# Four gate and query units and the output projection as single fp32 matmuls with raw weights stationary

## What was changed

The units `gC`, `q`, `gB` and `gA` (`across`) and the output projection (`out_block`) are computed as single fp32 matmuls. A raw 128x128 weight block is stationary, and the 128 tokens of the own chunk with the sample's 4 tokens behind them (`W` = 132 columns) move, so the results come out transposed and the sample is no longer multiplied apart for these units. The weights of these units and of the output are no longer cut; their pieces stay in the ring until TensorE has read them. The normed own tokens `x_own` are made ahead of `gC` (one 512 KB load by GpSimd's queue, nine VectorE operations). The transposes of `q` and `gB` go away, the gates are applied after the transposes of the branches, the decay of the retention query moves behind the sum, four stores move from ScalarE's queue to GpSimd's, and sample rows of `k` are multiplied at half-step 30 where they stood at 28. `y` leaves in four parts of 3, 3, 1 and 1 blocks of 132 columns, where it had three of 512, 256 and 256 and one apart for the sample.

```diff
+ACROSS = ("gC", "q", "gB", "gA")
+W_SLOT = (1, 0, 1, None, None, None, None, 1, 2)
...
+W = P + DS
+Y_BLOCKS = ((0, 1, 2), (3, 4, 5), (6,), (7,))
...
-for _i, _hs in enumerate((7, 12, 18, 23, 26, 28, 31)):
-    SAMPLE_AT[_hs] = [(2 + _i, _p) for _p in range(4)]
+for _u, _hs in ((2, 7), (7, 30), (8, 31)):
+    SAMPLE_AT[_hs] = [(_u, _p) for _p in range(4)]
...
-for _u, _hs in ((5, 22), (6, 25), (7, 27), (8, 30)):
-    FEED += [("w", _u, p, _hs + p // 2) for p in range(4)]
+for _u, _hs in ((5, (22,) * 4), (6, (25,) * 4), (7, (27, 27, 28, 29)), (8, (30, 30, 31, 31))):
+    FEED += [("w", _u, p, _hs[p]) for p in range(4)]
 FEED += [("x", 7 + _j, None, 38 + 4 * _j) for _j in range(NCH - 3)]
...
-FEED += [("o", e, None, 58 + e // 2 if e < 8 else 54 + e) for e in range(N_OUT)]
+FEED += [("o", e, None, 60) for e in range(N_OUT)]
...
+UNCUT = [i for i, f in enumerate(FEED) if f[0] == "o" or (f[0] == "w" and UNITS[f[1]] in ACROSS)]
+CUT = [i for i, f in enumerate(FEED) if f[0] not in "ts" and i not in UNCUT]
...
-                    sp.wait_ge(S_["act_cut"], before + 1)
+                    if before not in UNCUT:
+                        sp.wait_ge(S_["act_cut"], read_count(before))
...
+            def across_bank(name, h):
+
+                return bank_of(name)[:, h * W:(h + 1) * W] if h < H - 1 else smp[:, 0:W]
+
+            def across(name, half):
+
+                u = U[name]
+                if half == 0:
+                    pe.wait_ge(*bank_free(name))
+                    if name == "gC":
+                        pe.wait_ge(S_["x_own_set"], 2)
+                        pe.wait_ge(S_["kvr_s_set"], 1)
+                        pe.wait_ge(S_["qr_s_set"], 1)
+                    else:
+                        pe.wait_ge(S_[{"q": "gc_last_set", "gB": "q_last_set", "gA": "gb_last_set"}[name]], 1)
+                for k in range(4 * half, 4 * half + 4):
+                    i = feed_index("w", u, k // 2)
+                    if k % 2 == 0:
+                        pe.wait_ge(*arrived(i))
+                    for h in range(H):
+                        at = (k % 2) * GW + h * DH
+                        mm = pe.matmul(across_bank(name, h), raw_piece(i)[:, at:at + DH], x_own[:, k, :],
+                                       start=(k == 0 and h in (0, H - 1)), stop=(k == KD - 1), skip_group_check=True)
+                        if k == 4 * half + 3 and h == 0:
+                            mm.then_inc(S_["hs_done"], 1)
+                    if k % 2 == 1:
+                        mm.then_inc(S_["raw_read"], 1)
...
-                if hs == 20:
-                    pe.wait_ge(S_["q_s_set"], 1)
-                    turn_one("q_s", tok_s[:])
-                if hs == 23:
-                    pe.wait_ge(S_["q_tok_set"], 1)
-                    turn_heads("q", ga)
-                if hs == 27:
-                    pe.wait_ge(S_["gb_set"], 1)
-                    turn_heads("gB", ga)
-                if hs == 28:
-                    pe.wait_ge(S_["gb_s_set"], 1)
-                    turn_one("gB_s", tok_s[:])
...
-                        out_sample(range(2 * (hs - N_HS + 3), 2 * (hs - N_HS + 5)))
-
-            def out_sample(es):
-
-                for e in es:
-                    i = feed_index("o", e)
-                    pe.wait_ge(*arrived(i))
-                    piece = raw_piece(i)
-                    if e == 4 * OUT_BRANCHES.index("B"):
-                        pe.wait_ge(S_["mix_bs_set"], 1)
-                    h = e % 4
-                    for g in range(4):
-                        mm = pe.matmul(smp[32 * g:32 * g + 32, 0:2 * P], mix_s[:, e // 4, 32 * h:32 * h + 32],
-                                       piece[:, g * 2 * P:(g + 1) * 2 * P], start=(e == 0), stop=(e == N_OUT - 1),
-                                       skip_group_check=True)
-                    mm.then_inc(S_["raw_read"], 1)
...
-            mixes = {"C": (mix_c_hi, mix_c_lo), "B": (mix_b_hi, mix_b_lo), "A": (mix_a_hi, mix_a_lo)}
-            def out_rows(e, cols):
-
-                m_hi, m_lo = (t[:, e % 4, :] for t in mixes[OUT_BRANCHES[e // 4]])
-                return three_pass(out_bank(cols), m_hi, m_lo, wo_part(e, 0)[:, cols], wo_part(e, 1)[:, cols],
-                                  e == 0, e == N_OUT - 1)
+            def out_block(i, n, e):
+
+                piece = raw_piece(feed_index("o", e))
+                at = Y_BLOCKS[i][n] * P
+                return pe.matmul(out_bank(i, n), piece[:, at:at + P], mix[:, e // 4, e % 4, :], start=(e == 0 and n == 0),
+                                 stop=(e == N_OUT - 1), skip_group_check=True)
 
             last = N_OUT - H
             for e in range(last):
...
-                for cols in Y_GROUPS:
-                    out_rows(e, cols)
-                out_sample((8, 9, 10, 11) if e == 7 else ())
...
-            pe.wait_ge(S_["mix_a_hi_set"], 1)
-            pe.wait_ge(S_["mix_a_lo_set"], 1)
-            for i, cols in enumerate(Y_GROUPS):
-                for e in range(last, N_OUT):
-                    if i == 0:
-                        wait_cut(feed_index("o", e))
-                    mm = out_rows(e, cols)
+            pe.wait_ge(S_["mix_a_set"], 1)
+            pe.wait_ge(*turn_read("oA_s"))
+            for i, blocks in enumerate(Y_BLOCKS):
+                for n in range(len(blocks)):
+                    for e in range(last, N_OUT):
+                        if i == 0 and n == 0:
+                            pe.wait_ge(*arrived(feed_index("o", e)))
+                        mm = out_block(i, n, e)
...
-                    ins = act.activation(wo_part(a, 0), src, ACT.Copy)
...
-                if hs == 11:
-
-                    act.wait_ge(S_["kn_set"], 1)
-                    act.wait_ge(S_["vc_set"], 2)
-                    act.dma_start(io["p_k"], kn[:, 1, :]).then_inc(S_["stored_kv"], 16)
-                    act.dma_start(io["p_v"], v_c[:, 1, :]).then_inc(S_["stored_kv"], 16)
-                    act.wait_ge(S_["vc_s_set"], 1)
-                    act.dma_start(io["s_k_new"], kn_s[:]).then_inc(S_["stored_kv"], 16)
-                    act.dma_start(io["s_v_new"], vc_s[:]).then_inc(S_["stored_kv"], 16)
...
-                    ins = dve.tensor_tensor(wo_part(a, 1), src, wo_part(a, 0).bitcast(F32), ALU.subtract)
...
+                if hs == 13:
+                    dve.wait_ge(S_["x_own_in"], 16)
+                    dve.wait_ge(S_["r_own_set"], 1)
+                    for k in range(KD):
+                        ins = dve.scalar_tensor_tensor(out=x_own[:, k, 0:P], in0=x_own[:, k, 0:P], scalar=ng[:, k:k + 1],
+                                                       in1=r_own[:, 0:P], op0=ALU.mult, op1=ALU.mult)
+                        if k < KD - 1:
+                            count[0] += 1
+                            ins.then_inc(S_["chain_v"], 1)
+                    ins.then_inc(S_["x_own_set"], 1)
+                    dve.tensor_tensor(x_own[:, :, P:], h_s[:, :, 0:DS], r_own[:, P:].unsqueeze(1).to_broadcast((P, KD, DS)),
+                                      ALU.mult).then_inc(S_["x_own_set"], 1)
...
-            dve.wait_ge(S_["raw_read"], len(MULTIPLIED))
-            dve.tensor_tensor(ys_out[:], smp[:, 0:2 * P], xs_res[:], ALU.add).then_inc(S_["ys_set"], 1)
-            for i, cols in enumerate(Y_GROUPS):
+            dve.wait_ge(S_["res_in"], 16)
+            for i, blocks in enumerate(Y_BLOCKS):
+                cols = slice(blocks[0] * W, (blocks[-1] + 1) * W)
                 dve.wait_ge(S_["y_done"], i + 1)
-                dve.tensor_tensor(y_out[:, cols], out_bank(cols), x_res[:, cols], ALU.add).then_inc(S_["y_set"], 1)
...
+            pool.dma_start(x_own[:, :, 0:P], io["x_T"][OWN].rearrange("p (k n) -> p k n", k=KD)).then_inc(S_["x_own_in"], 16)
+            pool.wait_ge(S_["kn_set"], 1)
+            pool.wait_ge(S_["vc_set"], 2)
+            pool.dma_start(io["p_k"], kn[:, 1, :]).then_inc(S_["stored_kv"], 16)
+            pool.dma_start(io["p_v"], v_c[:, 1, :]).then_inc(S_["stored_kv"], 16)
+            pool.wait_ge(S_["vc_s_set"], 1)
+            pool.wait_ge(S_["kn_s_set"], 1)
+            pool.dma_start(io["s_k_new"], kn_s[:]).then_inc(S_["stored_kv"], 16)
+            pool.dma_start(io["s_v_new"], vc_s[:]).then_inc(S_["stored_kv"], 16)
```

More of the change, by code:

```diff
@@ L44 @@
 U = {name: i for i, name in enumerate(UNITS)}
-W_SLOT = (1, 0, 1, 1, 1, 1, 2, 1, 2)
-SLOT_BEFORE = {u: max(v for v in range(u) if W_SLOT[v] == W_SLOT[u]) for u in range(len(UNITS)) if W_SLOT[u] in W_SLOT[:u]}
+ACROSS = ("gC", "q", "gB", "gA")
+W_SLOT = (1, 0, 1, None, None, None, None, 1, 2)
+SLOT_BEFORE = {u: max(v for v in range(u) if W_SLOT[v] == W_SLOT[u]) for u in range(len(UNITS))
+               if W_SLOT[u] is not None and W_SLOT[u] in W_SLOT[:u]}
 HS_U = {"kvC": 0, "qC": 8, "gC": 14, "q": 20, "gB": 24, "gA": 28}
@@ L99 @@
 FEED = [("f", k, None, k // 2 - 1) for k in range(KD)]
-FEED[KD - 1:] = [("s", 0, None, 2), FEED[-1]]
```

(112 more changed lines are left out.)

211 lines of the change are left out of this document (76 added, 135 removed).

## The program it belongs to

```python
h = _rmsnorm(x, norm_g)
proj = jnp.einsum('btd,de->bte', h, w_in)
qa, ka, va, ga, xb, gb, qc, kc, vc, gc = jnp.split(proj, SPLIT_IDX, axis=-1)
...
mixed = jnp.concatenate([oa * jax.nn.silu(ga), ob * jax.nn.silu(gb), oc * jax.nn.silu(gc)], axis=-1)
y = x + jnp.einsum('bte,ed->btd', mixed, w_out)
```

## Baseline

| what | before |
|---|---|
| time, median of 3 runs | 263.7 us (lowest 263.3) |
| the profiled execution: time, span of its slowest core | 262.93 us, 261.1 us |
| spans of the 8 cores | 259.5 to 261.1 us |
| TensorE matmul busy | 253.8 us (97%) |
| VectorE busy, ScalarE busy | 171.4 us (66%), 170.9 us (65%) |
| GpSimd busy | 35.1 us (13%) |
| chain that ended last | PE 75%, DVE 9%, ACT 7%, DMA 4% |
| HBM read, written | 38.47 MB, 1.84 MB |

### One profiled run, no edit

One profiled execution on the slowest core, in us unless ns is written; L12 is line 12 of the kernel. 1 busy time (PEld: TensorE's weight loads), 2 busy tenths in 40 slices (PEclk: granted clock), 3 DMA queues, 4 the chain that ended last, 5 costly groups with the idle time before them and its releaser, 6 DMA issues.

```text
span 261.1 us, 5084 instructions; the slowest of 8 cores (259.5 to 261.1 us)
## 1 busy us (share of the span) xinstructions
PE 253.8 (97%) x1978; PEld 207.0 (79%) x1978; DVE 171.4 (66%) x345; ACT 170.9 (65%) x319; POOL 35.1 (13%) x75
## 2 busy tenths in 40 slices
PE   7999999989999999999999999999999989999995
PEld 6669989978998998987776877767885768678874
DVE  2698793578687899966313489362499916895622
ACT  4598974584893468658399943997846597495300
POOL 2001869040101000030000102000000000000200
PEclk9999999999999999999999999999999999999999
DMA  6999999689939519599730002011020203079012
GB/s 169 282 356 311 344 299 321 188 219 288 286 122 274 184 55 271 181 281 323 220 108 0 3 0 80 0 40 43 1 80 3 85 37 83 3 211 283 10 63 80
DMA packets 12984, 40.40 MB, mean 155 GB/s; under 512 B 1696, under 2 KB 2992, under 8 KB 12960
## 3 DMA queue, kind: packets, MB, share of 16 engines
q1 hardware_dynamic: 11328, 37.29, 46.5%
q0 software_dynamic: 624, 1.84, 2.5%
q10 hardware_dynamic: 1008, 0.93, 1.0%
HBM read 38.47 MB, written 1.84 MB: 154 GB/s over the span
## 4 chain that ended last, share of the span: by engine, by line
PE 75%; DVE 9%; ACT 7%; DMA 4%; ACTq 2%; issue 1%; SPq 1%; DVEq 0%
PE product L526 15%; PE product L527 14%; PE product L528 14%; DMA slices<-in_slices 4%; PE sample L577 3%; DVE jobs_cv L1333 3%; PE gate L526 2%; PE gate L720 2%; PE gate L528 2%; PE gate L527 2%; PE sample L878 2%; PE state L733 2%; ACT ig L1040 2%; DVE jobs_tt L1367 1%; PE sample L526 1%; PE sample L527 1%
## 5 line engine op out<-in xcount | busy, mean ns | idle before, releaser
L526 PE MATMUL product<-w,xr_hi 128*128 128x512 f32 x128 | 52.3, 409 | 0.0
L527 PE MATMUL product<-w,xr_hi 128*128 128x512 f32 x128 | 50.4, 394 | 0.0
L1260 DVE SCALAR_TENSOR_TENSOR w<-raw,ng,w 128x512 fp32r<-128x512 f32 x64 | 43.6, 743 | 10.2 <-ACT w L970 10.2
L528 PE MATMUL product<-w,xr_lo 128*128 128x512 f32 x128 | 50.2, 393 | 0.0
L970 ACT ACTIVATE w<-raw,ng 128x512 fp32r<-128x512 f32 x64 | 40.4, 714 | 3.5 <-issue 3.5
L526 PE MATMUL product<-xr_hi,w 128*128 128x256 f32 (+1 forms) x112 | 32.5, 290 | 1.1 <-DVE xb L1391 1.1
L527 PE MATMUL product<-xr_lo,w 128*128 128x256 f32 (+1 forms) x112 | 31.5, 281 | 0.0
L528 PE MATMUL product<-xr_hi,w 128*128 128x256 f32 (+1 forms) x112 | 31.4, 280 | 0.0
L526 PEld LDWEIGHTS product<-w,xr_hi 128*128 128x128 f32 x128 | 24.2, 189 | 8.9 <-issue 4.2
L528 PEld LDWEIGHTS product<-w,xr_lo 128*128 128x128 f32 x128 | 24.1, 188 | 5.6
L527 PEld LDWEIGHTS product<-w,xr_hi 128*128 128x128 f32 x128 | 24.1, 188 | 4.5
(11 more groups left out here) (349 smaller groups left out, 520.6 us busy)
## 6 DMA issues: line engine op xcount, KB each, us to landing
raw<-in_w_units SPq DMA_DIRECT2D x32, 512.0 KB, 6.9
raw<-in_w_out SPq DMA_DIRECT2D x12, 512.0 KB, 4.5
raw<-in_x_T SPq DMA_DIRECT2D x11, 512.0 KB, 8.6
slices<-in_slices SPq DMA_DIRECT2D x7, 384.0 KB, 9.5
raw<-in_x_rows SPq DMA_DIRECT2D x5, 512.0 KB, 8.4
next_rows<-in_x_rows SPq DMA_DIRECT2D x1, 512.0 KB, 9.5
bias<-in_c_bias POOLq DMA_DIRECT2D x1, 512.0 KB, 7.3
x_res<-in_x_rows SPq DMA_DIRECT2D x1, 512.0 KB, 5.6
```

The costliest lines, as they stand in the source:

```text
L526: pe.matmul(out, a_hi, b_hi, start=first, stop=False)
L527: pe.matmul(out, a_hi, b_lo, start=False, stop=False)
L528: return pe.matmul(out, a_lo, b_hi, start=False, stop=last)
L1260: ins = dve.scalar_tensor_tensor(out=w_part(a, 1)[:, k, :], in0=src[:, kk * GW:(kk + 1) * GW], scalar=ng[:, k:k + 1], in1=w_part(a, 0)[:, ...
```

## Forecast, written ahead of the run

It took TensorE to bound the kernel nearly everywhere the change acts. Gains of 1.2, 0.8, 0.9, 1 and 0.4 us, together 4.3 us, against 2 us of stalls gave 261.2 us, range 257 to 266.

## Measured

The kernel now needs 2.5% more time.

The kernel with the change takes 270.19 us (median of 4 runs) beside 263.61 us before: a ratio of 1.0251, with a 95% interval of 1.0210 to 1.0292. It is slower. The profiled execution took 270.9 us, and its slowest core, core 6, has a span of 269.1 us.

The account below looks back on a forecast made before the run.

Parts of the forecast that it names:

- One fp32 matmul for three fp32r passes is nearly a wash in TensorE time.: On TensorE: four changed units 1.2 us less, the output 0.8 us less, dropped transposes of q and gB 0.9 us less.
- 1 us for waits that end: Fewer cuts on ScalarE and VectorE, mostly off the path, would end waits worth 1 us.
- 0.4 us for the tail: At the kernel's end, from the last add at 258.17 us: half the columns there would save perhaps 0.4 us.
- The gross sum: All predicted gains over the kernel, before stalls are charged: 4.3 us less.
- 2 us for stalls: Charge of 2 us for uncut pieces holding the ring, v's last piece waiting, and x_own's load and VectorE operations before gC.
- The net: The 4.3 us of gains against 2 us of stalls, given as a forecast of 261.2 us.
- The ring holds its pieces longer, so the last piece of v comes late.: At v: the last piece waits for the sample's rows of k, two half-steps later; part of the 2 us charge.
- The strongest way to the other side: Stalls of 2 to 3 us at each of gC, k and v, some 8 us in all, giving 267 us.

Follow-up runs that it names:

- the kernel with softplus and the state product moved: The changed kernel with an earlier own-token load, scaling at half-step 12, softplus back behind half-step 14, sample's state product at half-step 46; 266.49 us beside 264.46 before.
- the first attempt: The changed kernel with the own tokens' load ahead of the attention's loads on GpSimd's queue and their scaling at half-step 12; 271.01 us, ratio 1.0258.
- own tokens first: The changed kernel with the state's small load and the own tokens' load behind chunk 0's scale, scaling at half-step 12; median span 261.65 us against 267.7.

## Looking back

### Why the prediction was wrong

The prediction was 261.2 us with a range of 257 to 266 us, and the kernel took 270.2 us, 2.5% more than the 263.6 us before. **The main cause is the operand `x_own`, the normed own tokens that the four changed units stream: it came late, and TensorE stood idle for 4.3 us ahead of gC and then ran at half clock for about 6 us.** With that operand ready in time (its load and the small load of the recurrence's state issued earlier, its scaling one half-step earlier), the spans fell from 267.7 to 261.65 us beside 260.4 us of the kernel before, as medians of the cores at a mean clock of 0.95 or more on one chip. With the two smaller waits removed as well, one ahead of v and one ahead of the sample's state product, they fell to 256.05 us.

- *One fp32 matmul for three fp32r passes is nearly a wash in TensorE time.* Right, with the gain taken too small. A changed unit ran from 112.25 to 119.37 us in the trace, 7.12 us where 7.34 had been estimated and 7.65 was worked out for before. Six output matmuls take 1.35 us, so 96 take 21.6 us, where 22.0 had been estimated and 22.9 was worked out for before. With the transposes of q and gB this gives 4 x 0.53 + 1.3 + 0.9 = 4.3 us less work, where the prediction had 2.9 us.
- *Another 1 us for waits that end and 0.4 us for the tail; together 4.3 us less.* The gross sum held, 4.35 us being what the kernel gained once its three waits were removed, but not its parts, so that the match is partly luck. The work alone gives 4.3 us. The listed waits of TensorE still sum to 2.7 to 4.1 us by core with the three waits removed, beside 3.1 to 4.3 us before, so little of the 1 us came. The tail gained nothing: from the start of the last add to the end of the span it is 2.9 us before and after. The net was also 0.2 us off: 263.7 - 4.3 + 2 is 261.4 us, not 261.2.
- *2 us for stalls.* This is the step that failed, mis-sized by a factor of nearly six: removing the three waits gave back 267.7 - 256.05 = 11.65 us. The load and the scaling of the own tokens had been named as a risk, but they shared 2 us with the ring and were not laid against the schedule. The load waits for the norm of the queries and takes 9.4 us to land, the scalings take 2.2 us, and gC, which could have begun at 53.4 us, began at 57.7.
- *The clock.* Left out. The prediction counted a stall by its length, but the half clock behind the wait added about 2.9 us to its 4.3 us, and about 1.7 us to the 2.1 us at v, on the slowest core.
- *The ring holds its pieces longer, so the last piece of v comes late.* Wrong as the mechanism of the main wait at v. The ring showed only as a wait of up to 0.9 us on single cores. At v TensorE waited for VectorE, where the diff had put the 5.3 us of softplus ahead of v's cuts; with softplus at its old place the wait was gone, and the ring was as before. The whole diff has the move, the excerpt above does not, and the prediction passed over it.
- *The strongest way to the other side: stalls of 2 to 3 us at each of gC, k and v, 267 us.* The right direction and two of the three places, with gC too small: its wait and the half clock together were 7.2 us. The third place was the sample's state product, 2.5 us behind the read-out of the sample's retention output, which had moved from ScalarE to VectorE, where a convolution stood ahead of it.

### What to carry to other kernels

When a change gives an engine a new operand, lay out the operand's whole production (issue, landing, scaling, and what stands ahead of it in each engine's order) against the time at which it is wanted; here 45.86 + 9.4 + 2.4 us against 53.4 us shows the main wait. An idle TensorE can cost its wait and then the half clock behind it: the 4.3 us wait cost 7.2 us here, while half clock followed the waits of 2.1 and 2.5 us on some cores only. Where operations are moved between places or engines, read what they now stand ahead of: both smaller waits came from moves of a few small operations on VectorE or to it, not from the new matmuls.

### What the hardware showed beyond what was expected

On one chip TensorE's clock went to 0.81 of full speed in and behind the dense fp32 stretches (105 to 120 us on core 2 of the kernel with softplus and the state product moved), without any wait ahead of it, and in pairs of cores; it also stood at 16 to 28 us there, ahead of all changed units. In the trace of the result, and on cores 4 to 7 of the changed kernel on the second chip, the same matmuls ran at 1.00 where no wait stood ahead of them. On core 0 of that chip, with the three waits removed, 0.81 stood from 52 to 170 us without a break, fp32r work included. The Trainium skill's page "TensorE: Matmul & The Clock Gate" (section "Seeing it yourself") tells of a peak-current limiter that takes the clock of a whole die to 13/16, which is 0.81. The level agrees with the trace; that cores 0 and 1 fell at other times than cores 2 and 3 of the same die does not, and the measurement decides.

The 512 KB load of the own tokens on GpSimd's queue took 9.4 us to land in the trace of the result (issued at 45.86 us, core 6; the DMA engines were busy 0.99 of the time from 40 to 53 us). It took 11.0 us issued at 41.05 us (core 3, the first attempt) and 9.5 us issued at 39.51 us (core 6, own tokens first).
